# A hybrid encoder step on one core: one PSUM read placed earlier in the gate pairs, waits and residual adds of the first down pairs reordered, the first mixer tile's load issued earlier, two final copies given to ScalarE

## The chip, the cores and the metric

One core of a Trainium2 chip runs the whole program. The metric is device time in microseconds (us), the median of three executions for the kernel before. The engines are named as in the profile: PE is TensorE (PEld its weight loads), DVE VectorE, ACT ScalarE, POOL GpSimd, SP the engine that issues most DMAs.

## What is computed

One layer of an encoder trunk on 544 tokens (512 of a prompt, 32 of a running stream), width 1024, all in float32: a gated feed-forward block, a mixer with recurrences in chunks, a second gated feed-forward block, and a last norm.

```python
def trunk_layer(x, pos, C, n, m, R, g_ffn1, w_ffn1_gate, w_ffn1_up, w_ffn1_down, g_mix, w_in, ...):
    x = x + 0.5 * swiglu(rms_norm(x, g_ffn1), w_ffn1_gate, w_ffn1_up, w_ffn1_down)
    y, st = hybrid_mixer(rms_norm(x, g_mix), pos, C, n, m, R, w_in, b_gates, g_gn_mlstm, g_gn_ret, w_out)
    x = x + y
    x = x + 0.5 * swiglu(rms_norm(x, g_ffn2), w_ffn2_gate, w_ffn2_up, w_ffn2_down)
    return x, st

def swiglu(x, wg, wu, wd):
    return (jax.nn.silu(x @ wg) * (x @ wu)) @ wd
# after the layer: y = rms_norm(x, g_final); the hidden width of swiglu is 2816
```

## The kernel before

**Precision.** Every float32 operand of a product is split into a rounded part (hi, written by ACT with a copy to fp32r) and the rest (lo, written by DVE with a subtraction). A product is three passes, hi*hi, hi*lo, lo*hi, each one matmul of 128x272 (half of the 544 tokens).

**The two feed-forward blocks** (n = 0 and 1). The first four hidden tiles, `plain`, are ordinary products of weight units loaded by `load` into four slots of `w_raw`. The rest goes in pairs. A *pair* p (0 to 17) is one step of a seven-product scheme for a 2x2 block matrix product: seven blocks o = 0 to 6 of 12 matmuls each (4 k by 3 passes), in three PSUM banks, blocks 0, 2, 4 and 6 all in bank 0, 1 and 5 in bank 1, 3 in a bank of `core_banks` (`BANK`). Even p is a gate pair, odd p an up pair. Before block 4 and block 6 may overwrite bank 0, its last content must have been read. For block 4's content that read is `gate_second` in a gate pair (DVE, it adds `pair_gate_made`), and PE waits for it ahead of block 6. After pairs 2 to 9 (c = 1) and after pairs 10 to 17 (c = 2) come four *down pairs* d = 0 to 3 each, in the same scheme, whose seven products are added into the residual `xT` by `take_down` (DVE, it adds `down_taken`). So there are four first down pairs (d = 0) in the program. Their operands `h_op` are made in the last moment, by the DVE calls in `down_pair`. In the order of a first down pair blocks 0, 1 and 3 go first, then 2, 5 (half), 4, 5 (rest), 6.

**Weights.** For each step, blocks 1, 4 and 5 are loaded by SP (`load_blocks`), and POOL then adds another quarter into blocks 1 and 4 with a DMA that accumulates (`add_blocks`, `block_summed`). `sum_t2` and `sum_t4` (DVE) form blocks 2 and 6. `sum_t2` waits for the accumulated block 1. `next_hi` and `next_lo` split the next step's blocks while the present step runs. A DVE instruction that waits holds up all that stand behind it, as each engine takes its instructions in order.

**The first mixer tile** `in_first` (128x8x128, the first 128 columns of `w_in`) has a buffer of its own and is first read some 330 us after it is loaded. Its DMA stands in SP's order after the blocks of pair 1.

**The end.** In the last down pair (order `LAST_ORDER`, 0, 1, 3, 2, 5, 4, 6) the last two row tiles 6 and 7 of the output are scaled, turned by PE transposes (`turn_last`), copied to `y_tok` (`take_last`), the squares summed on PE (`sum_last`, `sum_old`), and the rows scaled on DVE and ACT (`scale_last`, `scale_chunk`) and stored.

## Time and profile before

| | |
|---|---|
| median of 3 runs | 1048.15 us (1047.95 to 1048.16) |
| the profiled execution's own time | 1048.64 us, of it the profile's span 1046.9 us |
| PE busy | 1034.8 us (99% of the span), 8235 matmuls |
| PEld / DVE / ACT / POOL busy | 1026.8 / 791.3 / 514.7 / 215.8 us |
| granted TensorE clock, mean | 0.997 |
| DMA moved | 142.13 MB, mean 136 GB/s |

PE has work for nearly the whole span, and its matmuls are pipelined: a row's length overlaps the next, so the distance between two starts (0.125 us for 128x272) tells the pace, and a longer distance is a stall.

### The profile page before, as it was taken

How to read it: one execution, taken by the hardware profiler on the slowest of the kernel's cores; microseconds unless marked ns; L12 is line 12 of the kernel's file. 1: busy time of each engine (PE TensorE's matmuls, PEld its weight loads, DVE VectorE, ACT ScalarE, POOL GpSimd, SP SyncE). 2: the span in 40 equal slices, each digit the busy share in tenths (PEclk: the TensorE clock that was granted, in tenths of full speed). 3: DMA queues.
4: the chain of work that ended last, by engine and by line, in shares of the span. 5: the costliest groups of instructions: out<-in, count | busy, mean ns of one | idle time of the engine just before them, and what ended most of it. 6: DMA issues, size and time to landing. Idle time of an engine off the chain costs nothing.

```text
span 1046.9 us, 20879 instructions
## 1 busy us (share of the span) xinstructions
PE 1034.8 (99%) x8235; PEld 1026.8 (98%) x8235; DVE 791.3 (76%) x1496; ACT 514.7 (49%) x943; POOL 215.8 (21%) x190
## 2 busy tenths in 40 slices
PE   9999999999999999999999999999999999999997
PEld 8999999999999999999999999999999999999996
DVE  6985589997899986655655556588568899789996
ACT  6453366644666664433222223445336664466654
POOL 1100221212122111310332223210012222222210
PEclk9999999999999999999999999999999999999998
DMA  8447787788878466445354223543777878887852
GB/s 228 118 80 177 169 178 168 170 182 170 183 161 176 98 139 136 76 68 82 68 81 75 68 74 69 142 91 86 177 162 162 187 160 171 179 178 167 175 108 97
DMA packets 217050, 142.13 MB, mean 136 GB/s; under 512 B 8684, under 2 KB 214676, under 8 KB 216824
## 3 DMA queue, kind: packets, MB, share of 16 engines
q1 hardware_dynamic: 160824, 110.98, 40.3%
q0 software_dynamic: 56048, 29.79, 22.3%
q8 instruction: 66, 1.08, 0.4%
q14 instruction: 32, 0.26, 0.1%
q10 hardware_dynamic: 80, 0.02, 0.0%
HBM read 135.80 MB, written 3.29 MB: 133 GB/s over the span
## 4 chain that ended last, share of the span: by engine, by line
PE 92%; DVE 3%; issue 2%; DMA 2%; ACT 1%; SPq 0%; DVEq 0%; ACTq 0%
PE dense L887 41%; PE dense L763 35%; PE core_banks L887 6%; PE core_banks L763 3%; PE dense L833 1%; DMA sum_ident<-sq 1%; PE core_banks L1130 1%; PE core_banks L1115 1%; PE core_banks L1133 1%; PE core_banks L1105 1%; DMA x_tok<-in_x_prompt 1%; DVE h_op L1823 1%; DVE w_lo L1781 1%; DVE h_raw L1811 0%; PE core_banks L1142 0%
## 5 line engine op out<-in xcount | busy, mean ns | idle before, releaser
L1318 ACT ACTIVATE w_hi<-w_src 128x512 fp32r<-128x512 f32 x182 | 113.2, 628 | 97.8 <-PE dense L887 55.8
L1318 ACT ACTIVATE w_hi<-w_raw 128x512 fp32r<-128x512 f32 x182 | 112.4, 629 | 77.7 <-PE dense L887 52.2
L887 PE MATMUL dense<-h_op,w_hi 128*128 128x272 f32 x768 | 147.9, 291 | 0.9 <-DVE h_op L1823 0.9
L1781 DVE TENSOR_TENSOR w_lo<-w_src,w_hi 128x512 fp32r<-128x512 f32 x182 | 124.6, 688 | 29.9 <-ACT w_hi L1318 28.1
L1781 DVE TENSOR_TENSOR w_lo<-w_raw,w_hi 128x512 fp32r<-128x512 f32 x182 | 123.9, 688 | 29.0 <-ACT w_hi L1318 27.0
L763 PE MATMUL dense<-xg_hi,w_hi 128*128 128x272 f32 x672 | 141.5, 292 | 0.0
L763 PE MATMUL dense<-xg_hi,w_lo 128*128 128x272 f32 x672 | 138.4, 288 | 0.0
L763 PE MATMUL dense<-xg_lo,w_hi 128*128 128x272 f32 x672 | 138.1, 287 | 0.0
L887 PE MATMUL dense<-x_late_hi,w_hi 128*128 128x272 f32 x432 | 125.7, 291 | 0.0
L887 PE MATMUL dense<-x_op_hi,w_lo 128*128 128x272 f32 x432 | 124.5, 288 | 0.0
L887 PE MATMUL dense<-x_late_hi,w_lo 128*128 128x272 f32 x432 | 124.4, 288 | 0.0
L887 PE MATMUL dense<-x_op_hi,w_hi 128*128 128x272 f32 x432 | 124.3, 288 | 0.0
L887 PE MATMUL dense<-x_late_lo,w_hi 128*128 128x272 f32 x432 | 124.0, 287 | 0.0
L887 PE MATMUL dense<-x_op_lo,w_hi 128*128 128x272 f32 x432 | 124.0, 287 | 0.0
L887 PEld LDWEIGHTS dense<-h_op,w_hi 128*128 128x128 f32 x768 | 120.1, 188 | 3.3 <-DVE xT L1910 3.3
L1725 DVE TENSOR_TENSOR w_lo<-w_raw,w_hi 128x1024 fp32r<-128x1024 f32 (+1 forms) x69 | 86.3, 1251 | 38.3 <-ACT w_hi L1264 38.2
L887 PE MATMUL dense<-h_op,w_lo 128*128 128x272 f32 x384 | 110.7, 288 | 0.0
L763 PEld LDWEIGHTS dense<-xg_lo,w_hi 128*128 128x128 f32 x672 | 105.1, 188 | 0.0
L763 PEld LDWEIGHTS dense<-xg_hi,w_lo 128*128 128x128 f32 x672 | 104.8, 188 | 0.0
L763 PEld LDWEIGHTS dense<-xg_hi,w_hi 128*128 128x128 f32 x672 | 104.5, 188 | 0.1
L1264 ACT ACTIVATE w_hi<-w_raw 128x1024 fp32r<-128x1024 f32 (+1 forms) x69 | 68.8, 999 | 31.4 <-PE dense L763 20.0
L887 PEld LDWEIGHTS dense<-x_late_hi,w_hi 128*128 128x128 f32 x432 | 81.2, 188 | 2.1 <-DVE rstd L1856 2.1
(365 smaller groups left out, 2390.3 us busy)
## 6 DMA issues: line engine op xcount, KB each, us to landing
w_raw<-in_w_ffn_up SPq DMA_DIRECT2D x43, 512.0 KB, 4.9
w_src<-in_w_ffn_gate SPq DMA_DIRECT2D x36, 512.0 KB, 5.2
w_raw<-in_w_in SPq DMA_DIRECT2D x31, 512.0 KB, 8.6
w_src<-in_w_ffn_gate POOLq DMA_DIRECT2D x36, 256.0 KB, 5.5
w_raw<-in_w_ffn_up POOLq DMA_DIRECT2D x36, 256.0 KB, 5.8
w_src<-in_w_ffn_down SPq DMA_DIRECT2D x16, 512.0 KB, 5.4
w_raw<-in_w_ffn_down SPq DMA_DIRECT2D x16, 512.0 KB, 5.4
w_raw<-in_w_ffn_down SPq DMA_DIRECT2D x16, 384.0 KB, 6.2
```

Source lines behind the costliest of these rows:

```text
L763: last = nc.tensor.matmul(out[:, half, 0:TH], w[:, s % 4, k, :], x(kt)[:, half * TH:(half + 1) * TH], start=start and n == 0 and m == 0, s ...
L833: last = nc.tensor.matmul(bank_of(u)[:, half, 0:TH], w[:, u, k, :], x(k)[:, half * TH:(half + 1) * TH], start=part == "hh" and k == 0, sto ...
L887: last = nc.tensor.matmul(out, w[:, k, :], x, start=o in OPENS and k == 0 and m == 0, stop=k == KH - 1 and m == 2, skip_group_check=o not ...
L1105: nc.tensor.matmul(X[:, 3, CH[c]], p(h, 1, CH[c]), p(h, 0, CH[c]), start=True, stop=True)
L1115: last = nc.tensor.matmul(X[:, b, o * V1:(o + 1) * V1], k_tail[:, c, :], v_tok[:, c, :], start=True, stop=True)
L1130: last = nc.tensor.matmul(out, score_tail[:, block], v_tok[:, c, :], start=True, stop=c == 0)
L1133: last = nc.tensor.matmul(out, sum_ident[:, block], state, start=False, stop=True)
L1264: nc.scalar.activation(w_hi[:, s % 4, 0:k_tiles(s), :], raw, ACT.Copy).then_inc(w_hi_ready, 1)
L1318: nc.scalar.activation(block_of(w_hi, n, o), source(e, o), ACT.Copy).then_inc(block_hi, 1)
L1725: nc.vector.tensor_tensor(w_lo[:, s % 4, 0:nk, :], unit_raw(s), w_hi[:, s % 4, 0:nk, :].bitcast(F32), ALU.subtract).then_inc(w_lo_ready, 1)
L1781: nc.vector.tensor_tensor(block_of(w_lo, n, o), source(g % 2, o), block_of(w_hi, n, o).bitcast(F32), ALU.subtract)\
L1823: nc.vector.tensor_tensor(lo, h_source(k, o), hi.bitcast(F32), ALU.subtract).then_inc(h_op_lo_ready, 1)
```

## The change

Six edits: (1) in gate pairs that have a pair of the same kind ahead of them in their group (12 in the program) `gate_second` stands ahead of `next_lo` 3, before it stood behind it; (2) in the first down pairs PE does the first three k of blocks 2, 4 and 6 ahead of the wait for the low part of the last operand; (3) there, `take_down` 4 stands ahead of `next_lo` 1 and not behind it; (4) the DMA of `in_first` is issued after the blocks of pair 0, and no more after those of pair 1; (5) in the last down pair `add_last` 1 stands behind `take_down` 4, and PE's `sum_last` 0 behind the first k of block 6; (6) tile 7's last copies (chunks 2 and 3 and the stream's tokens) are made by ACT (`take_tile_7`), with a semaphore of their own.

```diff
         out_taken = sem("out_taken")
+        tile_7_taken = sem("tile_7_taken")
         last_summed = sem("last_summed")
...
                     load_pair(p)
-                if n == 0:
-                    sp.dma_start(in_first[:, :, :], w_rows(w_in)[:, :, 0:P]).then_inc(in_loaded, 16)
+                    if n == 0 and p == 0:
+                        sp.dma_start(in_first[:, :, :], w_rows(w_in)[:, :, 0:P]).then_inc(in_loaded, 16)
                 for j in range(DT):
...
                     pe.wait_ge(block_lo, BLOCKS * g + 3)
+                    part(2, range(last_k))
                     pe.wait_ge(h_op_lo_ready, lo_made(n, k, 2))
-                    part(2, range(KH)).then_inc(product_done, 1)
+                    part(2, range(last_k, KH)).then_inc(product_done, 1)
                     pe.wait_ge(down_taken, BLOCKS * D + 2)
...
                     pe.wait_ge(down_taken, BLOCKS * D + 4)
+                    part(4, range(last_k))
                     pe.wait_ge(h_op_lo_ready, lo_made(n, k, 4))
-                    part(4, range(KH)).then_inc(product_done, 1)
+                    part(4, range(last_k, KH)).then_inc(product_done, 1)
                     pe.wait_ge(h_op_lo_ready, lo_made(n, k, 5))
...
                     pe.wait_ge(block_lo, BLOCKS * g + BLOCKS)
+                    part(6, range(last_k))
                     pe.wait_ge(h_op_lo_ready, lo_made(n, k, 6))
-                    part(6, range(KH)).then_inc(product_done, 1)
+                    part(6, range(last_k, KH)).then_inc(product_done, 1)
                     return
...
                         turn_last(0)
-                        sum_last(0)
                     if o in before:
...
                     if o == 6 and g == 2 * STEPS - 1:
-                        part(o, range(last_k))
+                        part(o, range(1))
+                        sum_last(0)
+                        part(o, range(1, last_k))
                         turn_last(1)
...
                 act.wait_ge(final_rstd, 1 if c < 2 else 2)
-                act.wait_ge(out_taken, DT - 1 if c < 2 else DT + 1)
+                act.wait_ge(out_taken, DT - 1 if c < 2 else DT)
+                if c >= 2:
+                    act.wait_ge(tile_7_taken, 1)
                 nc.scalar.activation(y_tok[:, c, cols], y_tok[:, c, cols], ACT.Copy, scale=rms_tok[:, 1, c:c + 1])\
                     .then_inc(y_done[c], 1)
+
+            def take_tile_7():
+
+                act.wait_ge(out_turned, DT)
+                j = DT - 1
+                turned = X[:, 3, :].rearrange("p (c d) -> p c d", c=2)[:, :, P:2 * P]
+                nc.scalar.activation(y_tok[:, 2:NC, j * P:D], turned, ACT.Copy)
+                nc.scalar.activation(y_tok[0:TS, NC, j * P:D], last_turn(NC, j), ACT.Copy).then_inc(tile_7_taken, 1)
 
...
                 scale_chunk(1, ACT_COLS)
+                take_tile_7()
                 last_times_gain(DT - 2, 1, 6)
...
                         if e == 0:
-                            gate_second(n, p)
+                            if not deferred:
+                                gate_second(n, p)
                         else:
...
                             h_to_lo(n, k, h_o)
+                        if e == 0 and o == 3:
+                            gate_second(n, p)
                     if not (ends and o == 6):
...
                     next_lo(n, g, 0)
+                    take_down(n, c, d, 4)
                     next_lo(n, g, 1)
-                    take_down(n, c, d, 4)
                     next_lo(n, g, 2)
...
                             add_last(0, sq_last[:, 1, :])
+                        if o == 4:
                             dve.wait_ge(end_added, 6)
                             add_last(1, sq_sum)
-                        if o == 4:
                             last_square(DT - 1, 1)
...
                             scale_last(1, DVE_COLS)
-                            take_last(1)
                 if g == STEP_LAST:
...
                 a, b = (0, 2) if step == 0 else (2, 4)
-                js = ((DT - 2, DT), (DT - 1, DT), (DT - 2, DT - 1))[step]
+                js = (DT - 2, DT) if step == 0 else (DT - 2, DT - 1)
                 m, width = js[0] - (DT - 2), js[1] - js[0]
-                bank = (X[:, 2, :], X[:, 3, :], dense[1][:, 1, :])[step]
+                bank = (X[:, 2, :], None, dense[1][:, 1, :])[step]
                 turned = bank.rearrange("p (c d) -> p c d", c=2)[:, :, m * P:(m + width) * P]
...
                 last.then_inc(out_taken, 1)
-                if step == 1:
-                    return
                 dve.wait_ge(final_root, 1 if step == 0 else 2)
...
                 dve.wait_ge(final_rstd, 1 if c < 2 else 2)
-                dve.wait_ge(out_taken, DT - 1 if c < 2 else DT + 1)
+                dve.wait_ge(out_taken, DT - 1 if c < 2 else DT)
+                if c == NC:
+                    dve.wait_ge(tile_7_taken, 1)
                 nc.vector.tensor_scalar(y_tok[0:n, c, cols], y_tok[0:n, c, cols], rms_tok[0:n, 1, c:c + 1], None, ALU.mult)\
```

**DVE in a gate pair** (pair 4; w_lo is the low part of the next step's block, rstd<-dense is the PSUM read of `gate_second`). Before:

```order
L1850 TENSOR_TENSOR sq<-core_banks,sq 128x272 [waits product_copied,product_done]
L1811 TENSOR_TENSOR h_raw<-h_raw 128x272 [waits pair_h_made]
L1811 TENSOR_TENSOR h_raw<-h_raw 128x272 [waits h_summed,pair_h_made]
L1781 TENSOR_TENSOR w_lo<-w_raw,w_hi 128x512 [waits block_hi]
L1856 TENSOR_TENSOR rstd<-dense,rstd 128x272 [waits product_copied,product_done]
L1823 TENSOR_TENSOR h_op<-h_raw,h_op 128x272 [waits h_op_hi_ready]
L1781 TENSOR_TENSOR w_lo<-w_raw,w_hi 128x512 [waits block_hi]
```

After:

```order
L1866 TENSOR_TENSOR sq<-core_banks,sq 128x272 [waits product_copied,product_done]
L1827 TENSOR_TENSOR h_raw<-h_raw 128x272 [waits pair_h_made]
L1827 TENSOR_TENSOR h_raw<-h_raw 128x272 [waits h_summed,pair_h_made]
L1872 TENSOR_TENSOR rstd<-dense,rstd 128x272 [waits product_copied,product_done]
L1797 TENSOR_TENSOR w_lo<-w_raw,w_hi 128x512 [waits block_hi]
L1839 TENSOR_TENSOR h_op<-h_raw,h_op 128x272 [waits h_op_hi_ready]
L1797 TENSOR_TENSOR w_lo<-w_raw,w_hi 128x512 [waits block_hi]
```

The read L1856 (L1872 after) went ahead of one 128x512 subtraction, block 3 of the next step.

**DVE in the first down pair after pair 9** (xT rows are `take_down`: here block 2, then block 4; L1769 is `sum_t2`). Before:

```order
L1781 TENSOR_TENSOR w_lo<-w_src,w_hi 128x512 [waits block_hi]
L1910 SCALAR_TENSOR_TENSOR xT<-dense,xT 128x272 [waits product_done]
L1820 SCALAR_TENSOR_TENSOR h_op<-h_raw,h_op 128x272 [waits h_op_hi_ready]
L1769 TENSOR_TENSOR w_raw<-w_raw 128x512 [waits block_lo,block_loaded1_5,block_summed1_1]
L1781 TENSOR_TENSOR w_lo<-w_raw,w_hi 128x512 [waits block_hi] x2
L1910 SCALAR_TENSOR_TENSOR xT<-dense,xT 128x272 [waits down_taken,product_done]
L1781 TENSOR_TENSOR w_lo<-w_raw,w_hi 128x512 [waits block_hi]
```

After:

```order
L1797 TENSOR_TENSOR w_lo<-w_src,w_hi 128x512 [waits block_hi]
L1926 SCALAR_TENSOR_TENSOR xT<-dense,xT 128x272 [waits product_done]
L1836 SCALAR_TENSOR_TENSOR h_op<-h_raw,h_op 128x272 [waits h_op_hi_ready]
L1785 TENSOR_TENSOR w_raw<-w_raw 128x512 [waits block_lo,block_loaded1_5,block_summed1_1]
L1797 TENSOR_TENSOR w_lo<-w_raw,w_hi 128x512 [waits block_hi]
L1926 SCALAR_TENSOR_TENSOR xT<-dense,xT 128x272 [waits down_taken,product_done]
L1797 TENSOR_TENSOR w_lo<-w_raw,w_hi 128x512 [waits block_hi] x2
```

`take_down` 4 stands one subtraction further ahead, behind the first block of the next step.

**SP around in_first** (w_src rows are the blocks of pair 0, w_raw rows with 128x4 those of pair 1). Before:

```order
L667 DMA w_src<-in_w_ffn_gate 128x4x256 [waits unit_done]
L667 DMA w_src<-in_w_ffn_gate 128x4x128 [waits unit_done]
L667 DMA w_src<-in_w_ffn_gate 128x4x256 [waits unit_done]
L667 DMA w_raw<-in_w_ffn_up 128x4x256 [waits w_lo_ready]
L667 DMA w_raw<-in_w_ffn_up 128x4x128 [waits w_lo_ready]
L667 DMA w_raw<-in_w_ffn_up 128x4x256 [waits w_lo_ready]
L688 DMA in_first<-in_w_in 128x8x128
L651 DMA w_raw<-in_w_ffn_down 128x6x128 [waits w_lo_ready,block_lo]
```

After:

```order
L668 DMA w_src<-in_w_ffn_gate 128x4x256 [waits unit_done]
L668 DMA w_src<-in_w_ffn_gate 128x4x128 [waits unit_done]
L668 DMA w_src<-in_w_ffn_gate 128x4x256 [waits unit_done]
L689 DMA in_first<-in_w_in 128x8x128
L668 DMA w_raw<-in_w_ffn_up 128x4x256 [waits w_lo_ready]
L668 DMA w_raw<-in_w_ffn_up 128x4x128 [waits w_lo_ready]
L668 DMA w_raw<-in_w_ffn_up 128x4x256 [waits w_lo_ready]
L652 DMA w_raw<-in_w_ffn_down 128x6x128 [waits w_lo_ready,block_lo]
```

The 512 KB load moved past three loads that wait for a semaphore of the last plain unit.

## Rows read from the trace of the kernel before

**Rows 1.** What PE's weight loads waited for: us in total, times, longest.

```profile
PEld dense L887 <- DVE xT L1910: 3.3, 12, 0.4
PEld dense L887 <- DVE rstd L1856: 2.1, 12, 0.2
```

**Rows 2.** Chain of waits, 263 to 285 us: start, length.

```profile
264.50 9.02 PE dense L887 x72
...
275.03 9.23 PE dense L887 x72
```

**Rows 3.** Timeline of DVE, then of PE, in gate pair 4 (start, length).

```profile
276.90 0.68 DVE L1781 TENSOR_TENSOR w_lo<-w_raw,w_hi 128x512 fp32r<-128x512 f32 x1
277.50 0.43 DVE L1856 TENSOR_TENSOR rstd<-dense,rstd 128x272 f32<-128x272 f32 x1
...
277.74 0.29 PE L887 MATMUL dense<-x_late_hi,w_lo 128*128 128x272 f32 x1
277.99 0.39 PE L887 MATMUL dense<-x_late_hi,w_hi 128*128 128x272 f32 x1
```

**Rows 4.** Timeline of DVE in the first down pair after pair 9.

```profile
208.55 0.44 DVE L1910 SCALAR_TENSOR_TENSOR xT<-dense,xT 128x272 f32<-128x272 f32 x1
...
211.29 0.44 DVE L1910 SCALAR_TENSOR_TENSOR xT<-dense,xT 128x272 f32<-128x272 f32 x1
...
212.60 1.29 DVE L1781 TENSOR_TENSOR w_lo<-w_raw,w_hi 128x512 fp32r<-128x512 f32 x2
213.80 0.44 DVE L1910 SCALAR_TENSOR_TENSOR xT<-dense,xT 128x272 f32<-128x272 f32 x1
214.15 0.68 DVE L1781 TENSOR_TENSOR w_lo<-w_raw,w_hi 128x512 fp32r<-128x512 f32 x1
...
218.58 0.44 DVE L1910 SCALAR_TENSOR_TENSOR xT<-dense,xT 128x272 f32<-128x272 f32 x1
```

**Rows 5.** Timeline of PE there: starts of blocks 2, 4, 6, and next pair's 2.

```profile
209.49 0.49 PE L887 MATMUL dense<-h_op,w_hi 128*128 128x272 f32 x2 [0.22 <-DVE h_op L1823]
...
211.85 0.45 PE L887 MATMUL dense<-h_op,w_hi 128*128 128x272 f32 x2
...
214.29 0.52 PE L887 MATMUL dense<-h_op,w_hi 128*128 128x272 f32 x2
...
219.08 0.52 PE L887 MATMUL dense<-h_op,w_hi 128*128 128x272 f32 x2
```

**Rows 6.** Timeline of SP: blocks of pair 0; in_first.

```profile
29.43 2.67 SPq L667 DMA_DIRECT2D w_src<-in_w_ffn_gate  x3
...
50.50 0.51 SPq L688 DMA_DIRECT2D in_first<-in_w_in  x1
```

**Rows 7.** The load of in_first (L688): issue to landing.

```profile
DMA to landing us min/median/max: 14.2/14.2/14.2
```

**Rows 8.** Pair 1's accumulation into block 1 (L2480), issued 52.9: issue to landing.

```profile
DMA to landing us min/median/max: 13.3/13.3/13.3
```

**Rows 9.** The same in block n = 1, issued 710.4: issue to landing.

```profile
DMA to landing us min/median/max: 5.4/5.4/5.4
```

**Rows 10.** All loads from w_in: issue to landing.

```profile
DMA to landing us min/median/max: 5.6/8.7/20.2
```

**Rows 11.** Timeline of POOL, DVE and PE around pair 0: accumulation, sum_t2, block 6.

```profile
35.73 1.49 POOL L2480 DMA_DIRECT2D w_src<-in_w_ffn_gate  x1 [13.47 <-DMA w_src<-in_w_ffn_gate]
...
45.94 0.69 DVE L1769 TENSOR_TENSOR w_src<-w_src 128x512 f32<-128x512 f32 x1
...
53.96 0.69 DVE L1781 TENSOR_TENSOR w_lo<-w_src,w_hi 128x512 fp32r<-128x512 f32 x1 [1.14 <-ACT w_hi L1318]
...
69.52 0.43 DVE L1856 TENSOR_TENSOR rstd<-dense,rstd 128x272 f32<-128x272 f32 x1
...
70.02 0.37 PE L887 MATMUL dense<-x_late_hi,w_hi 128*128 128x272 f32 x1
```

**Rows 12.** Timelines of DVE, then of PE, at the end.

```profile
1035.05 0.43 DVE L1910 SCALAR_TENSOR_TENSOR xT<-dense,xT 128x272 f32<-128x272 f32 x1
...
1038.62 0.42 DVE L1910 SCALAR_TENSOR_TENSOR xT<-dense,xT 128x272 f32<-128x272 f32 x1
...
1034.06 0.28 PE L887 MATMUL dense<-h_op,w_lo 128*128 128x272 f32 x1
...
1035.65 0.50 PE L887 MATMUL dense<-h_op,w_hi 128*128 128x272 f32 x2
...
1038.14 0.29 PE L887 MATMUL dense<-h_op,w_lo 128*128 128x272 f32 x1
```


## The prediction

> **What bounds the kernel now.** I read the page first: PE is busy 99% of the span, so only two things can move the time, gaps between matmuls and the stretch at the end where PE has nothing left. Then the waits of PEld [rows 1]: DVE's read L1856 (`gate_second`) holds PE up 12 times, together 2.1 us, and L1910 (`take_down`) 12 times, together 3.3 us. The chain of waits says where: most stretches of 72 matmuls take 9.02 us, those that hold block 6 of a later gate pair 9.23 [rows 2]. Then the timelines of PE and DVE around each place the change touches. The reader is to see whether DVE, at such a place, has come from an idle time (then an edit of its order moves one read) or has worked without a pause (then it can only swap one lateness for another). PE's pace is 0.125 us from start to start. A stall costs its gap and some 0.10 more, since the first matmul behind it is 0.39 long and not 0.29 [rows 3].
>
> **1. Gate pairs.** Block 5's twelve matmuls end with the one at 277.74, so block 4's last started at 276.24 and was over at 276.53. DVE is ready at 276.90, but a 128x512 subtraction (0.60 to the next start) stands there, then `gate_second` 277.50 to 277.93. PE could have gone on at 277.87 and starts block 6 at 277.99 [rows 3]. In the new order the read runs 276.90 to 277.33, 0.5 us before PE asks. What is pushed back is the low part of a block for the next step, by 0.35, and PE reads that some 10 us later. So the stall goes: 9.23 - 9.02 = 0.21 [rows 2], and 0.12 + 0.10 = 0.22 by the timeline. 12 times 0.22 is **-2.6 us**. Lower bound of the gain: the 2.1 of [rows 1].
>
> **2. First down pairs (four).** DVE works here without a pause, from `up_last` of the pair before to the next down pair. PE stalls ahead of block 2 (209.49, waits for the low part of an operand), ahead of block 6 (214.29), and in the next pair ahead of block 2 (219.08), each time just behind a DVE row [rows 4, 5]. Now step by step in the new order.
> Block 2 need not wait any more: its low part comes 0.4 later than `take_down` 0 (208.55 to 208.99), and the latter is all that its first nine matmuls want. PE goes on at 209.12, 0.37 earlier. Block 2 ends 0.37 earlier and half of block 5 too, so PE stands ahead of block 4 at 211.37. That needs `take_down` 2, and DVE reaches it at 211.26 whatever PE does (before 211.29), done 211.70. PE starts block 4 at 211.76 and pays the 0.10 of a restart: before it was 211.85 with nearly none. The first stall has only moved: gain 0.03.
> Block 4's last matmul now starts at 211.76 + 0.11 + 11 x 0.125 = 213.24 and is over at 213.53. DVE comes to `take_down` 4 at 213.20 (it took one subtraction fewer: the two start at 212.60 and 213.20), **waits 0.36**, and runs 213.56 to 214.00. PE finds bank 0 free at 214.11: the second stall goes, 0.18 + 0.10 less.
> But the subtraction that was pushed back now starts at 213.91, ends its slot at 214.51, and the next one began at 214.15 before. Everything behind it on DVE is 0.36 late: five more subtractions, two sums, `take_down` 5 and 6, and `take_down` 0 of the next pair, which was at 218.58 and now comes at 218.94. PE stood waiting for just that row. It arrives 0.27 earlier and restarts at 219.44 and not 219.08. Behind that point both engines keep their distance. So each first down pair is **0.36 longer**, four times **+1.4 us**. Bounds: if all three stalls behaved as edits of PE's own queue, the first two would go (0.37 + 0.10 and 0.18 + 0.10, -0.75 each, -3.0 in all); the upper end is 0.36 plus one restart, +1.9 in all. I take +1.4, since DVE has no idle time there in which the swap could be absorbed.
>
> **3. The load of in_first.** It is first read 327 us after its issue [rows 6], so no earlier landing is worth anything. What counts is what queues behind it. Before, it was issued at 50.50, right behind pair 1's blocks, and took 14.2 us to land, at 64.7 [rows 6, 7]. Pair 1's accumulation into block 1, issued 52.9, took 13.3 us, to 66.2 [rows 8]; its twin in the second feed-forward block, where no in_first stands ahead, 5.4 us [rows 9]. So the accumulation sat out the load. Pair 1 had the time: no wait of DVE for that block shows. In the new order in_first is issued at 29.43 + 2.67 = 32.1 [rows 6], ahead of pair 0's accumulation, issued 35.73 [rows 11]. With the same 14.2 it lands at 46.3, and the accumulation 1.5 behind it (66.2 against 64.7), at 47.8. `sum_t2` of pair 0 is at 45.94 [rows 11]. DVE would wait 1.9. Is there slack behind it? From there DVE's one idle time of over 0.5 us, 1.1 ahead of 53.96, is a wait for ACT, which had itself waited for an eviction by DVE; and at 69.52 `gate_second` ends 0.07 ahead of PE's block 6 of pair 0, whose first matmul is already stretched to 0.37 [rows 11]. So the delay comes through: **+1.9 us**, once. Between 0, if the load takes the shortest time of any from w_in, 5.6, behind pair 0's blocks [rows 10], and more, if it is as slow as the longest, 20.2. I take its own 14.2, since it is the same tile at the same addresses behind the same kind of queue.
> The Trainium skill (DMA: Bandwidth & Descriptors, Queues, rings and completion order) says that each DMA engine takes turns between queues packet by packet. By that rule the accumulation would share the engines with in_first and not sit it out, and the term would be near 0; this case's 13.3 against 5.4 us disagrees, and the measurement decides here.
>
> **4. The end.** PE's last block 6 started at 1035.65, behind `sum_last` 0, which waited for two additions on DVE; `take_down` 4 stood behind them at 1035.05, though block 4's last matmul was over at 1034.34 [rows 12]. Now `take_down` 4 starts at 1034.38, PE's first three matmuls of block 6 at 1034.87, the sums' four small matmuls (about 0.45) at 1035.34, and the rest follows without a wait: 1035.65 - 1034.87 is 0.78, less 0.45 for the sums and 0.10 for one more restart, so block 6 ends 0.22 earlier. `take_down` 6 was at 1038.62 only because two copies of tile 7 stood ahead; block 6's last matmul, 1038.14 + 0.29, was over at 1038.43 [rows 12]. With those copies on ACT it starts at 1038.25, and all behind it moves by **-0.4 us**. ACT has two scalings, the two copies and then the gain on tile 6, for which it waits for that very `take_down` 6; two short copies (128x256 and 32x128) fit in that wait. If they did not, what they overrun by would come back, 0.3 at most.
>
> **Sum.** -2.6 + 1.4 + 1.9 - 0.4 = +0.3. The profiled execution took 1048.64, so 1048.9; the median of the runs is 0.5 lower, so **1048.5 us**.
>
> **Rivals.**
> (a) *in_first delays nobody*: the accumulation gets its share of the DMA engines while in_first is under way, or the load lands early. It decides below a landing of 12.3 us after issue (45.94 - 1.5 - 32.1). For it: most w_in loads take 8.7 [rows 10]. Against: [rows 7 to 9]. Then -2.6 + 1.4 - 0.4 = -1.6, 1046.5. The rule of the Trainium skill named above would make this the case to come.
> (b) *The down pairs' stalls really go*, because DVE's lateness at the next pair is absorbed: its part is -3.0 and not +1.4, so the sum is -4.1, 1044.0; with (a) as well -6.0, 1042.1. Against: DVE rows without a gap up to the stall at 219.08.
> (c) *Half of it*: the swap costs nothing and gains nothing (DVE's wait is shorter by what PE is earlier). Then 1047.1.
> (d) *The slower side*: in_first takes 16 us or more. Each us of it is a us of the end, as DVE has no slack there. From 16.1 us on the sum passes +2.1; at 20.2 it would be +6.3, 1054.4. For it: w_in loads range up to 20.2 [rows 10], and 1.25 MB are queued ahead. Against: before it had the same ahead of it and took 14.2.
>
> **Chances.** My forecast 0.42, (a) 0.20, (b) 0.14, (c) 0.16, (d) 0.08. A measurement of this kernel can tell 0.2%, 2.1 us. Mine, (a) and (c) lie within it, (b) is faster, (d) slower; with a few hundredths of (a) falling below for a larger gain at the end: faster 0.19, same 0.73, slower 0.08. The range 1046.0 to 1049.9 holds mine, (a) and (c), with 0.5 below (a) and my own upper bounds (+0.5 for the down pairs, +0.9 for a later landing) above.
>
> **What would show it.** Right: stretches with a gate pair at 9.02, no wait for `gate_second` among PE's; in the first down pairs no gap ahead of block 2, one of about 0.4 ahead of block 4, and one of some 0.8 ahead of the next pair's block 2; DVE idle about 0.36 ahead of `take_down` 4; pair 0's accumulation landing 12 us after issue and not 5, DVE idle at `sum_t2` near 46; the last block 6 split by the sums. Wrong: an accumulation that lands below 10 us, or a next pair's block 2 that starts on time.

## The result, and the profile after

The changed kernel took 1049.74 us (median of 13 runs, 1048.06 to 1051.03), the kernel before 1047.67 beside it (13 runs, 1047.17 to 1048.16). The ratio is 1.0018, 95% interval 1.0010 to 1.0027: **1.9 us slower**, between 1.0 and 2.8. Forecast were 1048.5 and a range of 1046.0 to 1049.9. The profiled execution took 1049.74, its span is 1048.0, 1.1 more than before.

Most rows of the changed kernel bear out the steps; one of them came out larger than forecast.

**Gate pairs.** What PE's weight loads waited for (us in total, times, longest), in the changed kernel:

```profile
PEld dense L888 <- DVE xT L1926: 5.1, 9, 0.8
...
PEld dense L888 <- DVE rstd L1872: 0.4, 1, 0.4
```

and its chain of waits between 266 and 287 us:

```profile
266.87 9.02 PE dense L888 x72
...
277.40 9.02 PE dense L888 x72
```

and the row of DVE that block 6 of gate pair 4 waits for:

```profile
279.26 0.43 DVE L1872 TENSOR_TENSOR rstd<-dense,rstd 128x272 f32<-128x272 f32 x1
```

`gate_second` is L1872 here. Of its 12 waits of [rows 1] one is left, of 0.4, and that is a new one in pair 0 (below). The second of these stretches is the one that took 9.23 in [rows 2]. `take_down`'s waits are fewer and longer.

**First down pairs.** Timeline of DVE in the changed kernel, in the first down pair after pair 9, against [rows 4]:

```profile
215.56 0.44 DVE L1926 SCALAR_TENSOR_TENSOR xT<-dense,xT 128x272 f32<-128x272 f32 x1 [0.32 <-PE dense L888]
215.92 1.28 DVE L1797 TENSOR_TENSOR w_lo<-w_raw,w_hi 128x512 fp32r<-128x512 f32 x2
...
220.95 0.44 DVE L1926 SCALAR_TENSOR_TENSOR xT<-dense,xT 128x272 f32<-128x272 f32 x1
```

Timeline of PE there, against [rows 5]:

```profile
213.31 0.29 PE L888 MATMUL dense<-h_op,w_lo 128*128 128x272 f32 x1
213.75 0.52 PE L888 MATMUL dense<-h_op,w_hi 128*128 128x272 f32 x2 [0.16 <-DVE xT L1926]
...
220.56 0.29 PE L888 MATMUL dense<-h_op,w_lo 128*128 128x272 f32 x1
221.44 0.52 PE L888 MATMUL dense<-h_op,w_hi 128*128 128x272 f32 x2 [0.59 <-DVE xT L1926]
```

The gap ahead of block 2 is gone. One of 0.44 stands ahead of block 4 (213.31 to 213.75), and one of 0.88 ahead of the next pair's block 2. DVE waits ahead of `take_down` 4.

**in_first.** The load, in the changed kernel (L689), and its issue to landing:

```profile
L689 SPq DMA_DIRECT2D in_first<-in_w_in x1: 715/715/715, 32.4 to 32.4; - x1
...
DMA to landing us min/median/max: 14.7/14.7/14.7
```

Pair 0's accumulation into block 1 (L2498), issued 35.96: who waited for it, and its issue to landing:

```profile
  DVE w_src L1785: 2.5, 1
...
DMA to landing us min/median/max: 12.5/12.5/12.5
```

Timelines of DVE at `sum_t2` of pair 0, and of PE at block 2 of pair 0, at pair 1's last matmul and at the first product of `down`:

```profile
48.53 0.69 DVE L1785 TENSOR_TENSOR w_src<-w_src 128x512 f32<-128x512 f32 x1 [2.54 <-DMA w_src<-in_w_ffn_gate]
```

```profile
63.86 0.29 PE L888 MATMUL dense<-x_op_hi,w_lo 128*128 128x272 f32 x1
66.04 0.39 PE L888 MATMUL dense<-x_op_hi,w_hi 128*128 128x272 f32 x1 [1.89 <-ACT sq L1351]
...
84.59 0.29 PE L888 MATMUL dense<-x_late_hi,w_lo 128*128 128x272 f32 x1
86.48 0.49 PE L764 MATMUL dense<-h_hi,w_hi 128*128 128x272 f32 x2 [1.60 <-issue]
```

The load landed at 47.1, the accumulation 1.4 behind it at 48.5, and `sum_t2` started at 48.53 instead of 45.94 [rows 11]. PE, which knew no wait there before, stood 2.05 us at 63.86 and 0.3 more at block 6 (72.17 to 72.59 from start to start). The first product of `down` starts 2.66 later than in the profile before (83.82): 0.23 of it is a longer start-up (the accumulation was issued at 35.96 and not 35.73), 2.36 the lateness of `sum_t2` behind that issue, 0.07 the rest. Where the lateness of DVE reaches PE is not where `sum_t2` is: ScalarE, behind a high part that waits for DVE, reads bank 0 of pair 0 late.

**The end.** Timeline of PE, then of DVE, in the changed kernel, against [rows 12]. Ahead of the end it runs 1.56 later than before (block 4's last matmul at 1035.62, before 1034.06):

```profile
1035.62 0.28 PE L888 MATMUL dense<-h_op,w_lo 128*128 128x272 f32 x1
...
1036.43 0.52 PE L888 MATMUL dense<-h_op,w_hi 128*128 128x272 f32 x2
...
1036.91 0.50 PE L1040 MATMUL dense<-ones,sq_last 128*128 128x1 f32 x4
...
1039.38 0.29 PE L888 MATMUL dense<-h_op,w_lo 128*128 128x272 f32 x1
```

```profile
1039.71 0.44 DVE L1926 SCALAR_TENSOR_TENSOR xT<-dense,xT 128x272 f32<-128x272 f32 x1 [0.43 <-PE dense L888]
```

Less 1.56 these are 1034.87, 1035.35, 1037.82 and 1038.15; the prediction had 1034.87, 1035.34, 1037.92 and 1038.25. In this one pair of profiles the parts add up: +2.66 at the first product of `down`, -1.10 from there to the end's stretch (12 gates at -0.22 and four first down pairs at +0.36 would be -1.2), -0.47 in it, together the span's +1.1.

### The profile page after: what moved, and what is told of

It reads as the page before. It is cut to its first block, busy times and chain, and to the rows that moved or that the text cites. A ratio compares the mean times of both kernels' runs of the same rounds, so it can differ in the third digit from the quotient of the medians.

```text
span 1048.0 us, 20875 instructions
## 1 busy us (share of the span) xinstructions
PE 1031.2 (98%) x8235; PEld 1024.9 (98%) x8235; DVE 789.1 (75%) x1494; ACT 515.2 (49%) x945; POOL 216.0 (21%) x190
## 4 chain that ended last, share of the span: by engine, by line
PE 85%; DVE 7%; DMA 3%; issue 3%; ACT 1%; SPq 0%; DVEq 0%; ACTq 0%
PE dense L888 37%; PE dense L764 33%; PE core_banks L888 6%; DVE w_lo L1797 2%; DMA w_src<-in_w_ffn_gate 2%; PE core_banks L764 2%; PE dense L834 1%; DVE xT L1926 1%; DMA sum_ident<-sq 1%; PE core_banks L1135 1%; PE core_banks L1120 1%; DVE h_op L1839 1%; PE core_banks L1138 1%; PE core_banks L1110 1%; DMA x_tok<-in_x_prompt 1%
## 5 line engine op out<-in xcount | busy, mean ns | idle before, releaser
L1741 DVE TENSOR_TENSOR w_lo<-w_raw,w_hi 128x1024 fp32r<-128x1024 f32 (+1 forms) x69 | 86.3, 1251 | 38.5 <-ACT w_hi L1269 38.4
L888 PEld LDWEIGHTS dense<-x_op_hi,w_hi 128*128 128x128 f32 x432 | 81.1, 188 | 2.1 <-ACT sq L1351 2.1
```

Of the source, the lines that this page charges most:

```text
L888: last = nc.tensor.matmul(out, w[:, k, :], x, start=o in OPENS and k == 0 and m == 0, stop=k == KH - 1 and m == 2, skip_group_check=o not ...
L1741: nc.vector.tensor_tensor(w_lo[:, s % 4, 0:nk, :], unit_raw(s), w_hi[:, s % 4, 0:nk, :].bitcast(F32), ALU.subtract).then_inc(w_lo_ready, 1)
```

## The experiments

Each is a kernel with part of the change, or with it altered. Every group ran on one chip beside the kernel before, in five rounds. The kernel before had medians of 1047.43, 1047.62, 1047.67 and 1047.72 in them; 0.1% is 1.05 us. A difference in us is the measured ratio times the time of the kernel before; the medians alone give nearly the same, except where said.

### One part at a time

**Gates alone**

```diff
                         if e == 0:
-                            gate_second(n, p)
+                            if not deferred:
+                                gate_second(n, p)
...
+                        if e == 0 and o == 3:
+                            gate_second(n, p)
```

> The kernel before with the gate edit alone (gate_second ahead of the low part it stood behind). My theory: the 12 stretches of 9.23 us become 9.02, so 12 x 0.22 = 2.6 us less (ratio about 0.9975). Rival: the pushed-back low part makes PE wait somewhere else, and the kernel gains less than 1 us.

Measured: 1044.88, ratio 0.9974 (0.9964 to 0.9983), -2.7 us. The stall goes and does not come back elsewhere; the rival falls.

**First down pairs alone** (PE's and DVE's half)

```diff
+                    part(2, range(last_k))
                     pe.wait_ge(h_op_lo_ready, lo_made(n, k, 2))
-                    part(2, range(KH)).then_inc(product_done, 1)
+                    part(2, range(last_k, KH)).then_inc(product_done, 1)
...
+                    take_down(n, c, d, 4)
                     next_lo(n, g, 1)
-                    take_down(n, c, d, 4)
```

> The kernel before with the edits of the four first down pairs alone, on PE and DVE. My theory: DVE is the bound there and the pushed-back low part makes the next pair 0.36 late, four times: 1.4 us more (ratio about 1.0014), with the stall ahead of block 2 of the next down pair at 0.8 us. Rival: the stalls really go and the kernel is 3.0 us faster; second rival: no change.

Measured: 1049.05, ratio 1.0016 (1.0008 to 1.0025), +1.7 us. The gap ahead of the next pair's block 2 is 0.87 from start to start. The rival of -3.0 is excluded, and so is "no change".

**The load of in_first alone**

```diff
                 for p in PAIRS[0]:
                     load_pair(p)
-                if n == 0:
-                    sp.dma_start(in_first[:, :, :], w_rows(w_in)[:, :, 0:P]).then_inc(in_loaded, 16)
+                    if n == 0 and p == 0:
+                        sp.dma_start(in_first[:, :, :], w_rows(w_in)[:, :, 0:P]).then_inc(in_loaded, 16)
```

> The kernel before with the load of in_first moved ahead of pair 0's accumulation, alone. My theory: pair 0's accumulation sits it out, DVE waits at sum_t2 of pair 0 until about 48.5 us, and nothing behind absorbs it: 2.6 us more by the profile of the changed kernel (my prediction had 1.9), and, if this load is also what makes the times of the changed kernel spread over 3 us, a spread of 2 us or more between the runs where the kernel before has 1. Rival: it costs under 0.5 us and the extra time comes from the other edits.

Measured: 1050.62 (1049.23 to 1053.81), ratio 1.0029 (1.0018 to 1.0039), +3.0 us. The load landed after 15.0. By these figures it is about as large as what the gates gain; with the interval of 1.9 to 4.1 it can't be said which is larger. Its times spread over 4.6 us, as the expectation had it.

**The end alone**

```diff
                         turn_last(0)
-                        sum_last(0)
...
-                        part(o, range(last_k))
+                        part(o, range(1))
+                        sum_last(0)
+                        part(o, range(1, last_k))
...
+                take_tile_7()
...
-                            take_last(1)
```

> The kernel before with the edits of the end alone (tile 7's copies by ScalarE, take_down of block 4 ahead of the two additions, sum_last 0 behind the first matmul of block 6). My theory: 0.4 us less (ratio 0.9996, hardly to be told from 1). Rival: ScalarE's copies come back on the path and it is 0 to 0.3 us more.

Measured: 1046.88, ratio 0.9998 (0.9990 to 1.0006), -0.2 us. As forecast this is too small to be told from nothing by times. Its profile shows it: from `take_down` 5 to `take_down` 6 it takes 5.28 (1034.04 to 1039.32), before it 5.75 (1032.87 to 1038.62), the same -0.47 as in the changed kernel.

The four sum to -2.7 + 1.7 + 3.0 - 0.2 = +1.8, against +1.9 for the whole.

### Do the parts add up without in_first?

The changed kernel, with the load of in_first put back behind pair 1's blocks.

> The changed kernel with the load of in_first put back behind pair 1's blocks. My theory: the terms add, so it is 1.2 to 1.6 us faster than the kernel before (by the parts measured alone, -2.7 + 1.7 - 0.2 = -1.2; by my prediction -1.6), and the spread of its runs is that of the kernel before, without runs 3 us above the lowest. Rival: the other three edits cost together what they do not cost alone, and it stays within 0.5 us of the kernel before.

Measured: 1046.22, ratio 0.9986 (0.9974 to 0.9998), -1.5 us. The terms add; moving this one line back makes the changed kernel 3.3 us faster. Eleven of the 12 times lie within 1.6 us, one is 5 us above, so a single late run is nothing that belongs to in_first. That part of the expectation fell.

### Which half of the down edit costs?

**PE's half alone**: the waits as in the first part of the diff, DVE's order as before.

> The kernel before with PE's half of the edit of the first down pairs alone: its waits for low parts stand ahead of the last group of matmuls, and DVE's order is as before. My theory: DVE's order sets the end of that region, so the gap ahead of block 2 moves ahead of block 4 and the time stays within 0.3 us. Rival: PE's half by itself takes the first stalls away, up to 0.47 each in four places, 1.9 us less, and it is DVE's half alone that costs.

Measured: 1047.79, ratio 0.9997 (0.9988 to 1.0005). Its timeline of PE:

```profile
210.34 0.29 PE L887 MATMUL dense<-h_op,w_lo 128*128 128x272 f32 x1
210.78 0.39 PE L887 MATMUL dense<-h_op,w_hi 128*128 128x272 f32 x1 [0.15 <-DVE xT L1913]
```

No gap ahead of block 2, one of 0.44 ahead of block 4: the stall has moved, and nothing is won.

**DVE's half alone**: `take_down` 4 ahead of one low part.

> The kernel before with DVE's half of the edit of the first down pairs alone: take_down of block 4 ahead of one low part. My theory: this half carries the whole cost. PE's block 4 ends no earlier than before, so DVE waits 0.4 for its last matmul, and the next pair's block 2 is that much later: 1.4 to 1.7 us more than before. Rival: the cost needs both halves, and this one is within 0.5 us.

Measured: 1048.96, ratio 1.0016 (1.0008 to 1.0025), +1.7 us. The same as both halves together. Its DVE waits 0.32 at `take_down` 4, and the gap ahead of the next pair's block 2 is again 0.88. So the cost is DVE's alone: it waits for a row that it used to reach late, and has nothing behind in which to make up for it.

**The down edit with one swap more**: what is late is `take_down` 0 of the next pair, so it goes ahead of the last low part of this one.

```diff
                     take_down(n, c, d, 6)
+                    take_down(n, c, d + 1, 0)
                     next_lo(n, g, 6)
                     return
...
-                    take_down(n, c, d, o)
+                    if d != 1 or o != 0:
+                        take_down(n, c, d, o)
```

> The kernel before with the edits of the first down pairs (both halves, as in the run of them alone, which cost 1.3 to 1.7 us) and one more swap: take_down of block 0 of the next down pair ahead of the last low part that DVE makes for the first one. My theory: what the edit cost was this row's lateness. It now ends 0.6 us earlier than in that run, at 218.8 on the clock of the kernel before, PE goes on at 218.85 where it was 219.08, and the kernel is 0.8 to 1.0 us faster than before, 2.3 less than without the swap. Rival: the lateness passes to the next rows of DVE in the second down pair, and it stays 0.5 us or more slower than before.

Measured: 1047.15, ratio 0.9995 (0.9984 to 1.0005), -0.5 us, which is 2.2 less than without the swap. I had expected 0.8 to 1.0 less than the kernel before; the interval (-1.7 to +0.5) holds that and no difference at all. Timeline of its DVE (the x2 row is `take_down` 6 and the next pair's `take_down` 0), then of its PE:

```profile
217.45 0.78 DVE L1913 SCALAR_TENSOR_TENSOR xT<-dense,xT 128x272 f32<-128x272 f32 x2
218.15 0.68 DVE L1784 TENSOR_TENSOR w_lo<-w_raw,w_hi 128x512 fp32r<-128x512 f32 x1
```

```profile
218.01 0.29 PE L887 MATMUL dense<-h_op,w_lo 128*128 128x272 f32 x1
218.28 0.52 PE L887 MATMUL dense<-h_op,w_hi 128*128 128x272 f32 x2
```

The gap of 0.87 has become one of 0.27. The order of rows on DVE, not the waits on PE, was the price, and the lateness does not pass on to the second down pair.

### Why is the load so slow?

A load of in_first is 128 columns of each row of w_in, whatever the columns. In the next two runs only the columns of the early load differ from the run of in_first alone (`P:2 * P` as here, `8 * P:9 * P` in the second); the mixer then reads the wrong columns and does the same work on them.

```diff
-                        sp.dma_start(in_first[:, :, :], w_rows(w_in)[:, :, 0:P]).then_inc(in_loaded, 16)
+                        sp.dma_start(in_first[:, :, :], w_rows(w_in)[:, :, P:2 * P]).then_inc(in_loaded, 16)
```

> The kernel before with the load of in_first moved early, and that load taking columns 128 to 256 of w_in in place of 0 to 128 (same shape, the output is not the reference's). In the kernel before, the loads of w_in that are slow begin at columns 0, 1024, 2048 and 3072, and the others land in about half of the time. If the place of the columns makes the load slow, it lands in under 9 us, pair 0's accumulation in under 8, DVE waits under 0.3 at sum_t2 and the kernel is within 0.5 us of before. Rival: the load is slow because of what is queued with it, lands after 14 to 15 us again and costs 2.6 to 3.0 us.

Measured: 1048.07, ratio 0.9999 (0.9990 to 1.0007). The load, then pair 0's accumulation (L2480), each with its issue to landing:

```profile
L688 SPq DMA_DIRECT2D in_first<-in_w_in x1: 707/707/707, 32.6 to 32.6; - x1
...
DMA to landing us min/median/max: 9.8/9.8/9.8
```

```profile
L2480 POOL DMA_DIRECT2D w_src<-in_w_ffn_gate x1: 1487/1487/1487, 36.2 to 36.2; - x1
...
DMA to landing us min/median/max: 7.7/7.7/7.7
```

> As the run with columns 128 to 256, but the early load of in_first takes columns 1024 to 1152 of w_in (the output is not the reference's). If it is the distance of 4096 bytes in a row of w_in that makes a load slow, this one lands after 14 to 15 us as columns 0 to 128 do, pair 0's accumulation after 12 to 13, and the kernel is 2.5 to 3 us slower than before. Rival: only the first columns of w_in are slow, and it lands after 10 us and costs nothing.

Measured: 1050.07, ratio 1.0023 (1.0013 to 1.0033), +2.4 us. The same rows of this kernel:

```profile
L688 SPq DMA_DIRECT2D in_first<-in_w_in x1: 723/723/723, 32.1 to 32.1; - x1
...
DMA to landing us min/median/max: 14.2/14.2/14.2
```

```profile
L2480 POOL DMA_DIRECT2D w_src<-in_w_ffn_gate x1: 1487/1487/1487, 35.7 to 35.7; - x1
...
DMA to landing us min/median/max: 12.1/12.1/12.1
```

Same shape, same place in the queue, same load ahead of it: from column 128 it lands after 9.8 us (0.8 more than I expected, still early enough), from column 1024 after 14.2, and from column 0 after 14.7 to 15.0. So the columns at which it starts make it slow: columns 0 and 1024 lie 4096 bytes apart in a row, and column 128 lies 512 bytes behind column 0. Why they do is not shown. The kernel before has more loads of this shape: from columns 2048 and 3072 they land after 12.8 and 13.1, the ones issued next, from 2560 and 3584, after 8.9 and 8.6. But others of the mixer take up to 12.0, and the one from 1536, issued behind the one from 1024 (16.6), takes 20.2, so the columns are not all that counts there. In all three the accumulation lands 1.4 to 1.5 behind the load (42.4 and 43.9; 46.3 and 47.8; 47.1 and 48.5). It costs nothing when it lands at 43.9: `sum_t2` starts at 46.16 there, without a wait.

How it comes to land behind the load shows in the packets of the changed kernel (packets, MB, share of the 16 engines; q1 carries SP's loads, q0 GpSimd's accumulations). The first line is all that moved from 36 to 44 us, the second is q0 from 45.0 to 45.5:

```profile
q1 hardware_dynamic: 853, 0.45, 57.6%
...
q0 software_dynamic: 27, 0.01, 21.9%
```

Issued at 35.96, the accumulation moves not one packet before 45.0, though the engines are busy little more than half of the time, and then it overlaps the end of the load. In the kernel before its first packets come between 37 and 38, with columns 128 to 256 between 38 and 39, with columns 1024 to 1152 between 43 and 44. So what is lost is the time to its first packet. What keeps that packet back is not shown.

### Where do the scattered times come from?

The changed kernel once more.

> The changed kernel once more, for a second profile and more times. If the times above 1050 come from a granted clock that falls to half behind PE's 2 us wait in pair 0, as the profile of the in_first edit alone shows (15 matmuls 0.225 apart where they are 0.125 apart otherwise, 68.6 to 71.9), the median is again 1.5 to 2.5 us above before, single times again 3 us above the lowest, and the profile has such a stretch or has none and is at the low end. Rival: no such stretch and a time in the middle or above.

Measured: 1048.92 (1047.97 to 1053.67), ratio 1.0019 (1.0011 to 1.0028), +2.0 us, by the medians +1.25; the profiled execution took 1050.91. Its windows behind PE's wait in pair 0 (start:end, PE busy and count, PEld, DVE, ACT and POOL the same, granted clock, DMA share, GB/s), then PE's rows in such a stretch of the run of in_first alone:

```profile
67.50:70.60 3.10, 3.10 (x14) 3.10 (x15) 2.53 (x4) 2.72 (x5) 0.00 (x0) 0.50 0.00 0
70.60:73.70 3.10, 3.10 (x26) 3.10 (x26) 2.99 (x5) 3.10 (x6) 0.00 (x0) 1.00 0.00 0
```

```profile
68.21 0.39 PE L887 MATMUL dense<-x_op_hi,w_hi 128*128 128x272 f32 x1 [1.74 <-ACT sq L1346]
68.44 0.30 PE L887 MATMUL dense<-x_op_lo,w_hi 128*128 128x272 f32 x1
...
68.76 0.43 PE L887 MATMUL dense<-x_op_hi,w_hi 128*128 128x272 f32 x1
68.99 0.43 PE L887 MATMUL dense<-x_op_lo,w_hi 128*128 128x272 f32 x1
...
72.10 0.29 PE L887 MATMUL core_banks<-x_late_hi,w_hi 128*128 128x272 f32 x1
72.23 0.29 PE L887 MATMUL core_banks<-x_late_lo,w_hi 128*128 128x272 f32 x1
```

Behind its wait of about 2 us PE runs at a granted clock of 0.5 (1.2 GHz instead of 2.4) for some 3 us, with matmuls 0.227 apart. Two of the four profiles in which the load is early and slow have this stretch, and behind the start-up none of the ten without that wait has one. The length of the wait does not decide it: PE had stood idle for 1.74 and 2.07 us where it came, for 1.37 and 1.89 where it did not. Each row of this table is one profile, in us; the last column is from the start of `sum_t2` to the start of pair 1's last matmul:

```
kernel                     pair 0's       sum_t2   down's first   span    span less   sum_t2 to
                           accumulation            product                column 1    pair 1's end
before                        35.73       45.94      83.82       1046.9    1011.2       36.06
PE's half of down alone       35.78       45.87      82.68       1046.5    1010.7       36.08
columns 128 to 256            36.21       46.16      83.09       1046.7    1010.5       36.05
columns 1024 to 1152          35.73       47.83      84.95       1048.0    1012.3       36.05
in_first alone (half clock)   37.85       50.71      89.00       1052.1    1014.3       37.05
changed, in_first put back    36.03       45.63      82.93       1044.4    1008.4       36.75
changed                       35.96       48.53      86.48       1048.0    1012.0       36.06
changed again (half clock)    36.94       49.77      87.55       1049.2    1012.3       37.01
```

The last column tells two things. Lateness of `sum_t2` comes through to the end of pair 1 in full: it is 36.05 to 36.08 whether `sum_t2` waited or not (36.75 where `sum_t2` came earliest behind the accumulation's issue). And the half clock costs 1.0 more: some 13 matmuls at 0.1 each, less the wait of 0.3 at block 6, which these two profiles do not have.

Behind that, PE waits once more, at the first product of `down`: its first matmul needs a sigmoid-weighted value (SiLU, here `sq<-dense`) that ScalarE makes behind the high parts of the first two tiles of w_down, and it starts 0.10 behind the end of that row. Timeline of ScalarE in the changed kernel:

```profile
85.25 0.84 ACT L1269 ACTIVATE w_hi<-w_raw 128x768 fp32r<-128x768 f32 x1 [1.84 <-DMA w_raw<-in_w_ffn_down]
86.00 0.38 ACT L1382 ACTIVATE sq<-dense 128x272 f32<-128x272 f32 x1
```

From the start of the matmul ahead to the start of this one it takes 0.55 to 1.89 us in the 14 profiles, long and short with in_first early as well as late: 1.82 in the kernel before, 0.55 in the changed kernel with in_first put back, 1.89 in the changed kernel, 0.77 in its second profile. That is why the two profiles of the changed kernel need 50.5 and 50.6 from the accumulation's issue to the first product of `down`, though one of them has the half clock; this pair does not show that the half clock is free.

The start-up, too, varies in kernels of every kind, from 35.5 to 38.5, so two profiles must be compared from such a landmark on. Over all 25 runs of the changed kernel, the 12 with a mean granted clock of 0.996 or less took 1049.64 to 1053.67, the 13 above it 1047.97 to 1049.74; of 101 runs of the kernel before, 14 have such a low mean. The profiled execution of 1050.91 has the stretch, the one of 1049.74 has none. So low clock and long times go together, and the half clock behind the wait is a likely part of the spread. It is not shown to be all of it, since three profiles without such a stretch have a mean of 0.996 too, two of them with the long start-ups of 38.1 and 38.5.

### A better order

The changed kernel with in_first put back, the swap of `take_down` 0, and `take_down` 2 ahead of the low part that it stood behind.

```diff
-                    next_lo(n, g - 1, 6)
                     take_down(n, c, d, 2)
+                    next_lo(n, g - 1, 6)
```

> The changed kernel with in_first put back, and two more swaps on DVE in the first down pairs: take_down of block 2 ahead of the low part it stood behind, and take_down of block 0 of the next down pair ahead of the last low part of the first one. My theory: as DVE has no idle time there, only the last swap frees PE; of the 1.0 us that the three stalls take in each of four places (with their restarts) some 0.7 goes, so -2.8, with the gates -2.6 and the end -0.4 together 5 to 6 us faster than before, about 1042. Rival: the lateness only moves on into the second down pair, and it is about 1.5 us faster or less.

Measured: 1043.68 (6 runs), ratio 0.9954 (0.9940 to 0.9968), **4.8 us faster than the kernel before** (3.4 to 6.3; by the medians 3.9), and faster than both. This is below the 5 to 6 that I expected: two gaps of 0.26 and 0.29 from start to start are left in the first down pair after pair 9 (timeline of its PE, the first of them):

```profile
212.03 0.29 PE L888 MATMUL dense<-h_op,w_lo 128*128 128x272 f32 x1
212.29 0.52 PE L888 MATMUL dense<-h_op,w_hi 128*128 128x272 f32 x2
```

Beyond the run without in_first the two swaps bring 3.3 by the ratios, 2.5 by the medians and 2.2 by the profiles' spans less their start-ups. The down pairs' share is -4.8 + 2.7 + 0.2 = -1.9 where I had expected -2.8. The swap of `take_down` 0 is worth 2.2 to the down edit by itself. So `take_down` 2 brings between 0 and 1.1, which these runs do not resolve, and whether the last swap alone frees PE stays open.

## Why the forecast missed by 1.2 us

The change came out at +1.9 against the +0.3 of the sum, a miss of 1.6. That the time itself, 1049.74, is only 1.2 above the forecast of 1048.5 is luck: I took the median of the kernel before 0.5 below its profiled execution, and with more runs it is 1.0 below. As a change, +1.9 lies above the +1.7 to which the upper bounds of the range add up (0.3 + 0.5 + 0.9); the time lies inside the range, 0.16 below its end, by that same luck.

**Gates (-2.6): right.** -2.7 alone. The stretches with a gate pair read 9.02. In the changed kernel `gate_second` ends at 279.69 and PE reaches block 6 of that pair at 277.40 + 2.84 = 280.24, 0.55 later; the prediction had 0.5.

**First down pairs (+1.4): right.** +1.7 alone, interval 0.8 to 2.6. The step "the first stall has only moved" is the run of PE's half. The step "everything behind it on DVE is 0.36 late" is the run of DVE's half, and the swap of `take_down` 0 that takes it back. The profiles of before and after agree: 221.44 - 219.08 = 2.36 = 2.66 - 3 x 0.22 + 0.36, where 2.66 is what PE was late at the first product of `down`. Rivals (b) and (c) are excluded.

**in_first (+1.9): the mechanism right, the size too small; this is the step that failed.** Alone it is +3.0; the interval, 1.9 to 4.1, just holds the forecast, but the traces show more than 1.9, and so does the changed kernel against the one with in_first put back, 3.3. The prediction took the landing of 14.2 "since it is the same tile at the same addresses behind the same kind of queue". At its new place it took 14.7 and 15.0 (twice), and DVE waited 2.4 to 2.7 and not 1.9. The run with columns 1024 to 1152 is the prediction's own case: it landed after 14.2 at 46.3, the accumulation at 47.8, `sum_t2` at 47.83, each to a tenth as worked out. That lateness "comes through", as the prediction said, in full: 36.05 from `sum_t2` to pair 1's end, as before. Its span less the start-up is 1012.3 against a mean of 1010.8 for the three kernels above it, +1.5, and its times say +2.4 (1.4 to 3.4).

What the term lacked, by the table: behind the accumulation's issue `sum_t2` stands at 10.21 before, at 12.57 in the changed kernel, and at 12.83 and 12.86 with the landings of 15.0. That is +2.4 and twice +2.6 where the prediction had +1.9, so 0.5 to 0.7 of the missing 1.1 are the later landing. The prediction had nothing for a second cost: PE's wait can be followed by the half clock, 1.0 us where it comes. It came in two of four profiles; if it comes in half of all executions, that is 0.5 on the average, an estimate. Together this is some 3.0; the times are too coarse to test it closer. The spans less the start-up agree with it as far as they can, +3.5 for in_first alone and +3.7 and +3.9 in the changed kernel against the run with in_first put back: they hold besides the wait at the first product of `down`, which differs by 1.3 us between profiles of whatever kernel.

Rival (a) is what happened with columns 128 to 256, and only there. Its bound, a landing of 12.3, lies between the 9.8 that cost nothing and the 14.2 that did cost. Rival (d), 16 and more, was seen in no profile.

The rule of the Trainium skill (DMA: Bandwidth & Descriptors, Queues, rings and completion order) by which the engines take turns between queues would have had the accumulation share them with in_first and not sit it out. The trace of the changed kernel disagrees: for 9 us behind its issue the accumulation's queue moved nothing. In three kernels it landed 1.4 to 1.5 behind the load, when that took 9.8, 14.2 and 14.7. With a load that lands 4.9 later the accumulation, issued at nearly the same time, took 4.8 longer (12.5 against 7.7).

**The end (-0.4): right by the profile** (-0.47; `take_down` 6 at 1038.15 on the clock before, forecast 1038.25), and within the interval of the times. ScalarE's copies of tile 7 fit in the wait that was named for them:

```profile
1039.29 0.36 ACT L1539 ACTIVATE y_tok<-core_banks 128x256 f32<-128x256 f32 x1
1039.55 0.25 ACT L1540 ACTIVATE y_tok<-core_banks 32x128 f32<-32x128 f32 x1
1040.18 0.52 ACT L1513 ACTIVATE x_gain<-xT,gains 128x272 f32<-128x272 f32 x1 [0.38 <-DVE xT L1926]
```

## What to carry to other kernels

When an engine works without a pause, moving one of its rows forward pays only if the row that some other engine waits for next is not pushed back: here 0.36 of waiting, swapped in at a row that used to be reached late, cost 1.7 us over four places, and one more swap behind it gave 2.2 back. A transfer that nobody wants soon is not free where it stands: ask which transfer queues behind it, and who wants that one. And a term that rests on one landing time should be priced at both ends of a few landings, and with what a stall of PE may bring behind itself: here the landing came 0.5 to 0.8 later, and in two of four profiles the stall was followed by a half clock that cost 1.0.

## What the runs showed of the hardware

- 128 columns of w_in (512 bytes of each of 1024 rows) landed after 9.8 us from column 128, and after 14.2 to 15.0 from columns 0 and 1024, in the same place of the same queue. While the slow one was under way in the changed kernel the DMA engines were half busy and moved 40 GB/s (windows of the changed kernel, columns as above):

```profile
40.00:44.00 4.00, 4.00 (x34) 4.00 (x34) 3.14 (x4) 2.61 (x3) 0.00 (x0) 1.00 0.52 40
```

- The accumulating DMA issued 3.6 us behind that load moved its first packet at most 2.3 us after its issue without the load, at most 2.8 with the fast one, and 9 with the slow one in the changed kernel.
- A wait in which PE stood idle for 1.4 to 2.1 us was followed by 3 us at a granted clock of 0.5 in two profiles of four (idle for 1.74 and 2.07), and was not in the other two (1.37 and 1.89). It cost 1.0 us.
- The start-up, up to the issue of pair 0's accumulation, took 35.5 to 38.5 us in profiles of kernels that are alike up to there.
